# Order of weight loads, weight splitting and modulation sums at the entry of a fused block's middle part

**Profile.** The page is one execution under the profiler, slowest core; times in us unless marked ns, Lnnn a source line. Parts: engine busy times, 40 slices in busy tenths (PEclk is TensorE's granted clock), DMA queues, the critical chain, the costliest instruction groups (busy, mean ns, idle before and its releaser), DMA issues.

```text
span 2835.5 us, 36425 instructions
## 1 busy us (share of the span) xinstructions
PE 2619.1 (92%) x13906; PEld 2223.9 (78%) x13906; DVE 2163.9 (76%) x2718; ACT 1526.3 (54%) x1806; POOL 24.1 (1%) x46
## 2 busy tenths in 40 slices
PE   7889889898998889989989988899999999999997
PEld 6667769876777779868979976788888888888885
DVE  6777677778766777666766566798988989898896
ACT  2344444434344345436534345577777777777773
POOL 0000000000000000000000000000000000000000
PEclk8999999999999999999999999799999999999998
DMA  9744336576643455443125671599989999998994
GB/s 356 279 145 146 134 134 236 196 294 253 218 138 133 154 187 209 162 155 107 56 77 199 174 249 68 212 363 348 371 342 369 344 351 364 348 372 342 369 345 177
DMA packets 104753, 671.66 MB, mean 237 GB/s; under 512 B 11984, under 2 KB 12240, under 8 KB 27136
## 3 DMA queue, kind: packets, MB, share of 16 engines
q1 hardware_dynamic: 97584, 622.08, 59.1%
q0 software_dynamic: 6992, 47.19, 4.9%
HBM read 665.03 MB, written 4.19 MB: 236 GB/s over the span
## 4 chain that ended last, share of the span: by engine, by line
PE 66%; DVE 22%; ACT 5%; issue 4%; DMA 2%; PEld 0%; DVEq 0%; SPq 0%; ACTq 0%; PEldq 0%
PE bank L852 20%; PE bank L854 19%; PE bank L853 19%; DVE W_low L2275 8%; ACT W_high L1749 2%; PE bank L1287 2%; DVE work L2360 1%; DVE arena L2265 1%; PE bank L1629 1%; DMA W<-in_w_middle 1%; DMA W<-in_w_layer 1%; DVE work L2592 1%; DMA arena<-in_w_layer 1%; DVE acted L2575 1%; DVE work L2590 1%
## 5 line engine op out<-in xcount | busy, mean ns | idle before, releaser
L2275 DVE TENSOR_TENSOR W_low<-W,W_high 128x1024 fp32r<-128x1024 f32 x426 | 496.6, 1207 | 290.3 <-ACT W_high L1749 284.5
L1749 ACT ACTIVATE W_high<-W 128x1024 fp32r<-128x1024 f32 x426 | 421.8, 1039 | 406.8 <-PE bank L854 192.8
L853 PE MATMUL bank<-W_low,arena_parts 128*128 128x512 f32 (+1 forms) x1128 | 444.6, 394 | 0.0
L852 PE MATMUL bank<-W_high,arena_parts 128*128 128x512 f32 (+1 forms) x984 | 396.7, 403 | 23.9 <-DVE W_low L2275 13.6
L854 PE MATMUL bank<-W_high,arena_parts 128*128 128x512 f32 (+1 forms) x984 | 388.8, 395 | 0.0
L854 PE MATMUL bank<-hT_high,W_low 128*128 128x256 f32 (+2 forms) x1208 | 347.9, 288 | 0.0
L852 PE MATMUL bank<-hT_high,W_high 128*128 128x256 f32 (+1 forms) x1088 | 316.6, 291 | 26.8 <-DVE W_low L2275 18.7
L853 PE MATMUL bank<-hT_low,W_high 128*128 128x256 f32 (+1 forms) x1088 | 311.2, 286 | 0.0
L852 PE MATMUL bank<-W_high,hT_high 128*128 128x512 f32 (+1 forms) x640 | 263.1, 411 | 25.2 <-DVE W_low L2275 10.7
L852 PE MATMUL bank<-arena_parts 128*128 128x512 f32 x672 | 269.3, 401 | 1.5 <-issue 1.5
L853 PE MATMUL bank<-W_low,hT_high 128*128 128x512 f32 (+1 forms) x672 | 266.4, 397 | 0.0
(11 more groups left out here) (429 smaller groups left out, 4769.7 us busy)
## 6 DMA issues: line engine op xcount, KB each, us to landing
W<-in_w_layer SPq DMA_DIRECT2D x170, 1024.0 KB, 4.9
W<-in_w_expert SPq DMA_DIRECT2D x148, 1024.0 KB, 4.9
arena<-in_w_expert SPq DMA_DIRECT2D x114, 1024.0 KB, 4.9
W<-in_w_middle SPq DMA_DIRECT2D x58, 1024.0 KB, 4.9
arena<-in_w_layer POOLq DMA_DIRECT2D x40, 1024.0 KB, 7.6
consts<-in_w_expert SPq DMA_DIRECT2D x37, 1024.0 KB, 5.0
R<-in_w_expert SPq DMA_DIRECT2D x37, 1024.0 KB, 5.1
R<-in_rows_layer SPq DMA_DIRECT2D x70, 256.0 KB, 5.7
```

The costliest lines, as they stand in the source:

```text
L852: mm(bank, lhs[0], rhs[0], start=start, stop=False)
L853: mm(bank, lhs[0], rhs[1], start=False, stop=False)
L1749: do(high_slot(at, w)[:, cols], raw(at, w)[:, cols], ACT.Copy).then_inc(main_highs.filled[main_highs.slot(at, w)], 1)
L2275: tt(lows(at, w)[:, cols], raw(at, w)[:, cols], high_slot(at, w)[:, cols].bitcast(F32), ALU.subtract).then_inc(*low_ready.event(at))
```

**Old kernel.**

| | before |
|---|---|
| median of 3 runs | 2841.01 us (2837.86 to 2842.56) |
| profiled execution, its span | 2837.39 us, 2835.5 us |
| TensorE matmul (PE) busy | 2619.1 us, 92% |
| VectorE (DVE) busy | 2163.9 us, 76% |
| ScalarE (ACT) busy | 1526.3 us, 54% |

**Computes.**

```python
mod = c_act @ w_ada[l] + b_ada[l]                  # twelve chunks of 512
sh1, sc1, gt1, sh2, sc2, gt2 = split(mod, 6)
...
x = _layernorm(ALPHA * x + gt2 * y, ln_g[l, 1], ln_b[l, 1])

def gated_deltanet(x, w_in, conv_w, a_log, dt_bias, norm_w, w_out):
    proj = x @ w_in
    qkv = silu(causal_depthwise_conv(proj[..., :o1], conv_w))   # 4 taps
    z, b_logit, a_logit = ...
    q = l2_normalize(q) * (GDN_HEAD_K ** -0.5);  k = l2_normalize(k)
    beta = sigmoid(b_logit)
    g = -exp(a_log) * softplus(a_logit + dt_bias)
    o = gated_delta_rule_chunked(q, k, v, g, beta)
    ...
```

**Modification.** At the entry of the middle: the row loads `lnc`, `gconv`, `gpar` are issued one weight tile later in SyncE's list; ScalarE raises two tiles ahead of the first taps and one after the taps of each of the first seven tiles (before: one ahead and one after each of eight), so each raise in the loop is of a tile one place further on; VectorE lowers two tiles between the halves of `scale_x`, and takes the decay logits (`decays_in`) only after the first tile's taps. In the layers: the sums `ada` 8 and 10 and `next` 2 (m = 0) are closed at other points.

```diff
-            after = {("ba", 0, 0): [("lnc", 0), ("gconv", 0), ("gpar", 0)],
+            after = {("qkv", QKV[0], 0): [("lnc", 0), ("gconv", 0), ("gpar", 0)],
...
                 narrow_turned(("bf", 0), 4)
-                ada_column(8)
...
                         next(bg)
-                        if u == 4:
+                        if u in (1, 4):
                             hand_back()
-                            ada_column(9)
+                            ada_column(9 if u == 4 else 8)
...
                 def between_down(c):
-                    if l + 1 < DEPTH and c in (0, 3, 6, 8):
+                    if l + 1 < DEPTH and c in (1, 3, 6, 8):
                         next_column((c + 1) // 3)
...
             high_shifted_rows("gxT", 48, 56, late)
             keep_narrow(("ba", 0), 16)
-            high(1)
+            high(2)
...
-                high(1)
+                if n < 7:
+                    high(1)
                 if n:
                     silu(n - 1)
...
-                ada_in(8)
...
-                    if u == 4:
-                        ada_in(9)
+                    if u in (2, 4):
+                        ada_in(9 if u == 4 else 8)
...
-                    if j == 17:
+                    if j == 14:
                         ada_in(10)
...
-                    if l + 1 < DEPTH and c in (1, 5, 8):
+                    if l + 1 < DEPTH and c in (2, 5, 8):
                         next_in(c // 3)
...
             for n in range(2):
                 scale_x(Pass(LAYERS[-1]), "ln2", n)
+                low(1)
...
-            V.tensor_copy(cums[:, 0:8], par[:, 0:8])
-            low(1)
-            dve.wait_ge(*psum.full(v.at, ("ba", 0)))
+            def decays_in():
+                dve.wait_ge(*rows.full(v.at, ("gpar", 0)))
+                V.tensor_copy(cums[:, 0:8], par[:, 0:8])
+                dve.wait_ge(*psum.full(v.at, ("ba", 0)))
...
-                if n not in (1, 2, 6):
+                if n == 0:
+                    decays_in()
+                if n not in (0, 1, 2, 6):
                     low(1)
```

More of the change, by code:

```diff
@@ L3052, in _ @@
             dve.wait_ge(*rows.vacated(v.at, ("lnc", 0)))
-            dve.wait_ge(*rows.full(v.at, ("gpar", 0)))
             par = R[:, rows.slot(v.at, ("gpar", 0)), :]
@@ L3057, in _ @@
             t16 = tmp[:, 0:16]
-            V.tensor_copy(cums[:, 0:8], par[:, 0:8])
-            low(1)
-            dve.wait_ge(*psum.full(v.at, ("ba", 0)))
[L3061 to L3067, removed]
+            def decays_in():
+                dve.wait_ge(*rows.full(v.at, ("gpar", 0)))
+                V.tensor_copy(cums[:, 0:8], par[:, 0:8])
+                dve.wait_ge(*psum.full(v.at, ("ba", 0)))
+                pairs_ = banks[psum.slot(v.at, ("ba", 0))][:, 0:32].rearrange("p (t h) -> p t h", t=NT)
+                V.tensor_copy(b16, pairs_[:, :, 0:8])
+                tt(d16, pairs_[:, :, 8:16], par[:, 8:16].unsqueeze(1).to_broadcast([P, NT, GV]), ALU.add
+                   ).then_inc(*psum.frees(v.at, ("ba", 0)))
+                V.tensor_copy(nw, par[:, 16:144]).then_inc(*rows.frees(v.at, ("gpar", 0)))
+                dve.wait_ge(*psum.vacated(v.at, ("ba", 0)))
+                stt(t16, decays, -1.0, decays, ALU.mult, ALU.min).then_inc(*g_gate.event(v.at))
             def spread8(col):
```

**After the run.** The edit cost 0.58% of the run time.

The changed kernel takes 2858.98 us, median of 4 runs (2853.1 to 2861.52), beside 2840.23 us of the kernel before (also 4 runs): a ratio of 1.0058 (95% interval 1.0043 to 1.0072), slower by about 16.5 us. The profiled execution has a span of 2851.2 us. Over the whole span, busy times have hardly moved: from the page after, the span, busy time and instructions of each engine.

The account below looks back on a forecast made before the run. At the middle's entry TensorE was taken as bound by when the next projection tile is raised and lowered. The sum was 2841 + 17 (entry) - 4 (late sums), about 2854 us, range 2842 to 2863.

Parts of the forecast that it names:

- before the fifth tile: Middle entry: raise, silu and logarithm follow the product, a new TensorE stop of 7 to 8 us, net loss 4 to 5.
- at the sums of squares: Middle entry, ahead of the sums of squares: an estimated 3 us more lost.
- the seventh's queue: Middle entry, seventh tile: decay's exponentials, tap and root queue behind the raise, 6 to 7 us lost.
- behind the eighth: Middle entry, behind the eighth tile: an estimated 3 us lost.
- a lead of 8 us after the third tile: Middle entry: lowering tiles two and three early brings TensorE about 8 us ahead; perhaps 3 us remain at the fourth.
- The term mis-sized at the entry: Middle entry: gains and new stops together were to lose about 17 us.
- The term mis-sized in the layers: Late sums may return 0 to 4 us; TensorE waited 9.3 us at four, VectorE only 0.5 us for TensorE.
- the stop of 6.4 us before the second tile: Middle entry: TensorE's wait for the second tile's low half, held behind a row load, was to go, 6.4 us.
- The rival: ScalarE's new waits stay off the path; the 6.4 us stop and part of 9.3 us gained, 2832 us; faster, chance 0.08.

**Why the prediction was right, and where its sizes were off.**

**Main cause.** ScalarE's raise of weight tiles (writing their rounded high parts), moved one tile further on, makes the kernel slower, by 32 to 36 us taken alone. There are two places for high parts, so the raise waits until TensorE has finished the tile after the one just tapped; silu and the decays, which TensorE's next work waits for, directly or through VectorE, stand behind it in ScalarE's list. The prediction said this, and the runs show it. The kernel before with the raises alone changed took 2877.16 us, 35.8 us more; the whole change with the raises put back took 2824.87 us, 15.6 us less than the kernel before, and so about 32 us less than the changed kernel. With the raise left two tiles ahead but placed behind silu and the decays the kernel took 2834.22 us: about 25 of these 32 us are what queued behind a blocked raise. The other 7 us stay with the lead itself, which here brought nothing; where they arise was not tested apart, nor was a third place for high parts.

**The stops came where forecast.** The prediction named new stops of TensorE: 7 to 8 us before the fifth tile (measured 6.7), 3 us at the sums of squares (3.4), 6 to 7 us before the eighth tile (5.8; the prediction called it the seventh's queue), and 3 us behind the eighth (4.6). It forecast a lead of 8 us after the third tile, of which 3 us would remain at the fourth. Counted from ScalarE's first raise, TensorE ended the third tile after 25.6 us in the kernel before and after 17.7 us in the changed one, a lead of 7.9 us. It began the fourth after 29.7 us (1254.74 to 1284.44) and 27.7 us (1249.46 to 1277.14), so that 2.0 us remained.

**The term mis-sized at the entry.** The prediction put the net loss there at 17 us. The whole change took 1.0058 times the kernel before and the late modulation sums alone 0.9971 times; their quotient, 1.0087, is about 25 us, and the traces show 24.5 us from the first raise to the eighth tap. The prediction's steps priced stops and left the work at its old speed. But TensorE came out of its stop of 10.0 us at half its clock. These are stretches of the changed kernel: the last 5.5 us of the stop before the fourth tile; that tile; its first 6 us; a dense stretch further on; all from the fourth tile's start to the eighth tap (us from and to; length; busy of PE, PEld, DVE, ACT, POOL, with instructions; TensorE's granted clock; share of the DMA engines; GB/s):

```profile
1271.50:1277.00 5.50, 0.00 (x0) 0.00 (x0) 1.22 (x2) 4.90 (x9) 0.00 (x0) 0.50 0.01 4
1277.00:1285.80 8.80, 8.57 (x48) 8.37 (x48) 3.74 (x8) 0.00 (x0) 0.00 (x0) 0.66 0.00 0
1277.00:1283.00 6.00, 5.86 (x27) 5.86 (x28) 3.74 (x8) 0.00 (x0) 0.00 (x0) 0.50 0.00 0
1304.00:1311.00 7.00, 6.87 (x58) 6.66 (x57) 4.28 (x8) 2.42 (x6) 0.00 (x0) 1.00 0.17 69
1277.00:1353.40 76.40, 54.89 (x358) 53.64 (x359) 32.98 (x58) 28.16 (x41) 0.00 (x0) 0.79 0.20 69
```

And of the kernel before, the fourth tile, and all from its start to the eighth tap:

```profile
1284.40:1291.80 7.40, 7.35 (x48) 7.15 (x48) 5.54 (x11) 5.31 (x7) 0.00 (x0) 0.79 0.02 10
1284.40:1334.10 49.70, 47.68 (x356) 46.42 (x356) 32.77 (x57) 27.51 (x41) 0.00 (x0) 0.90 0.25 87
```

The granted clock is 0.50, 1.2 GHz, late in the stop and in the first 6 us of the tile behind it, and 0.66 on average in that tile, whose 48 matmuls take 8.57 us; before, after a stop of 4.1 us, the same tile took 7.35 us at 0.79. From the fourth tile's start to the eighth tap TensorE is idle 21.5 us instead of 2.0 and busy 54.9 us instead of 47.7, at a mean clock of 0.79 instead of 0.90. So about 19.5 us are stops and 7.2 us are the same work at a lower clock; less the 2.0 us of lead, that is the loss at the entry. The 7.2 us are the part that the prediction left out. The Trainium skill ("TensorE: Matmul & The Clock Gate", Part 1: The HAM clock gate) has the engine at 1.2 GHz by default and at 2.4 GHz once activity releases it; this trace agrees, with 0.50 late in the stop and 1.00 in the dense stretch shown. A busy engine does not always have 1.00 here: from 1316.0 to 1329.4 us, busy 13.23 of 13.40 us, the mean is 0.70.

**The term mis-sized in the layers.** For the modulation sums closed later the prediction allowed 0 to 4 us: it read TensorE's waits there as 9.3 us at four points, and held that VectorE, waiting only 0.5 us for TensorE, set the pace. The 9.3 us add the wait of the weight load to that of the matmul behind it. In TensorE's own list of the kernel before, 0 to 1235 us, it is 4.5 us at two points:

```profile
PE bank L1052 <- DVEq L2366: 4.5, 2, 2.3
```

Alone the late sums gained 8.2 us (5 to 11), more than this wait. These are the kernel before and the kernel with the late sums alone, from the span's start to ScalarE's first raise at the entry:

```profile
0.00:1254.74 1254.74, 1119.42 (x5912) 942.20 (x5913) 914.12 (x1407) 528.54 (x760) 21.87 (x44) 0.95 0.54 196
0.00:1245.91 1245.91, 1116.27 (x5912) 939.43 (x5913) 914.83 (x1407) 528.35 (x760) 21.96 (x44) 0.96 0.55 197
```

TensorE comes there 8.8 us sooner: it is idle 129.6 us instead of 135.3, and busy 1116.3 us instead of 1119.4 with as many matmuls. So the step that failed took one wait for all that could be gained: a short wait of VectorE says that it was busy, not that TensorE had nothing else ready. Besides the 4.5 us at the sums, 8.0 us went at TensorE's waits for bias rows that VectorE adds, and 12 us came back as waits for scores and for lowered weights (the rest behind a weight tile's high part, written by VectorE); smaller lines make up the rest. Which of the late sums gave the gain was not run, and single executions vary: the first raise comes at 1244.4 to 1249.5 us in the four traces with the late sums, at 1254.7 and 1257.4 us in the two without.

**The rest of the entry's change** (rows behind one more weight tile, two tiles lowered between the halves of the scaling, decay logits later) is a gain: all but the raises gave a ratio of 0.9945, the sums alone 0.9971, so about 7 us are its own, and the entry's stretch was 73.6 us with it and 80.2 us without. It shows as the stop of 6.4 us before the second tile, which the prediction counted as gained and which is 1.0 us there; the three parts were not run one by one.

**Luck in the sum.** The two errors partly cancelled: 25 - 8 is 17 us, forecast as 17 - 4 = 13. In the pair of profiled executions themselves 5.3 us are gained up to the first raise, 24.5 us lost at the entry and 3.6 us gained behind it, where the program is the same; the last is not explained.

**The other side.** The rival held that ScalarE's waits would stay off the path, for 2832 us. They did not, though its gains are real: with the raises put back the kernel reached 2824.87 us.

**What to carry to other kernels.**

Before work is moved ahead in an engine's list, ask which buffer it writes and who must let go of it: with two places a lead of one more tile only moves the wait to a point where other work queues behind it. Put work that can block last in its round, behind what the next engine is waiting for. Price a new stop of TensorE with the slower matmuls that follow it, count a stop once where a list names both its weight load and its matmul, and test the parts of a mixed change one by one: here gains of 8 and 7 us were hidden under a loss of over 30.

**What the runs showed of the hardware that was not expected.**

At the entry of the changed kernel each load of ScalarE's function table took 1.28 us, and the next activation began at once: after the load at 1290.46 us (to 1291.74) the logarithm began at 1291.75. Nor did time pass ahead of it: silu's last activation ended at 1290.44. The Trainium skill ("ScalarE: Activation LUTs", What ACT_TABLE_LOAD costs) gives about 2.66 us for a switch of sets, with a drain of about 1380 ns; here no such drain shows as idle time, and the measurement decides.
